# A two-block transformer kernel: the order of the last feed-forward products and of the tile updates behind them

### Which function is being tuned?

```python
def swiglu(x, w_gu, w_down):
    gate, up = jnp.split(x @ w_gu, 2, axis=-1)
    return (jax.nn.silu(gate) * up) @ w_down

def hybrid_layer(h, ...):
    h = h + 0.5 * rmsnorm(swiglu(rmsnorm(h, norm_g[0]), ffn1_gu, ffn1_down), norm_g[1])
    z = rmsnorm(h, norm_g[2]) @ w_in
...
    h = h + rmsnorm(mixed, norm_g[3])
    h = h + 0.5 * rmsnorm(swiglu(rmsnorm(h, norm_g[4]), ffn2_gu, ffn2_down), norm_g[5])
    gate = jax.nn.sigmoid(rmsnorm(h, norm_g[6]) @ ple_gate)
    h = h + rmsnorm((p_i @ ple_proj) * gate, norm_g[7])
    return h
```

### What does the change do?

The seventh products of units 6, 7 and 8 are held back and made behind the last unit's third product. The release of the ring slot that holds the down weights of unit 7 moves with them. VectorE now scales and updates the first tile before it takes the sums of the second. As the seventh product of unit 8 reads the arena at 4096 to 4608, the first scaled half moves to `row_sums[2]`, which is free there.

```diff
-        tail_gained = [arena[:, 4096:4608], tail_p1, arena[:, 4608:5120], tail_u4]
+        tail_gained = [row_sums[2], tail_p1, arena[:, 4608:5120], tail_u4]
...
                 v_.tensor_tensor(half(xn, 1), PS[:, 1, :], tail_u4, ALU.add).then_inc(S.y_made, 1)
                 gained(0)
+                settle()
+                gained(1)
+                mean_square(0)
+                updated(0)
                 dve.wait_ge(S.y_parts, 6 * m + 5)
                 v_.tensor_tensor(tail_u3, PS[:, 3, :], tail_u2, ALU.add)
                 settle()
-                gained(1)
-                mean_square(0)
                 v_.tensor_tensor(half(xn, 3), PS[:, 2, :], tail_u3, ALU.add).then_inc(S.y_made, 1)
                 dve.wait_ge(S.y_parts, 6 * m + 6)
                 v_.tensor_tensor(half(xn, 2), PS[:, 6, :], tail_u3, ALU.add).then_inc(S.y_made, 1)
-                updated(0)
+                settle()
                 gained(3)
                 gained(2)
                 mean_square(1)
...
+                KEPT = range(FF_UNITS - 5, FF_UNITS - 2)
...
                     last = down(d, 1)
                     done = emptied(2 * FF_UNITS + d - 1)
-                    if done is not None:
+                    if done is not None and d - 1 not in KEPT:
                         last.then_inc(unit_free[(u0 + done) % SLOTS], 1)
                     down(d, 2)
                     down(d, 3)
                     down(d, 5)
                     down(d, 6)
-                    down(d, 7)
+                    if d not in KEPT:
+                        down(d, 7)
                     down(d, 4).then_inc(S.down_done, 1)
...
                 down(FF_UNITS - 1, 3).then_inc(S.y_parts, 1)
+                for d in KEPT:
+                    last = down(d, 7)
+                    done = emptied(2 * FF_UNITS + d)
+                    if done is not None:
+                        last.then_inc(unit_free[(u0 + done) % SLOTS], 1)
                 down(FF_UNITS - 2, 7)
                 down(FF_UNITS - 1, 7).then_inc(S.y_parts, 1)
                 down(FF_UNITS - 2, 4)
                 down(FF_UNITS - 1, 4).then_inc(S.y_parts, 1)
```

### Where does the old version spend its time?

One profiled execution on the slowest core, in us unless ns is written; L12 is line 12 of the kernel. 1 busy time (PEld: TensorE's weight loads), 2 busy tenths in 40 slices (PEclk: granted clock), 3 DMA queues, 4 the chain that ended last, 5 costly groups with the idle time before them and its releaser, 6 DMA issues.

```text
span 2414.2 us, 28201 instructions
## 1 busy us (share of the span) xinstructions
PE 2198.2 (91%) x10664; PEld 1323.8 (55%) x10664; DVE 1080.8 (45%) x2079; ACT 382.7 (16%) x911; POOL 55.3 (2%) x95
## 2 busy tenths in 40 slices
PE   7999999999999999999999998888989987777776
PEld 6875548854886555884485543433437543222222
DVE  5665646655666665666322533333333342222222
ACT  1211232102210232110301100000013310000001
POOL 2100000000100000000000000000000000000000
PEclk9999999999999999999999999999999999888888
DMA  9452426532944344444472799999993299999997
GB/s 336 161 192 87 156 64 200 200 119 87 303 158 156 111 138 135 158 156 144 133 261 105 301 400 421 422 422 422 422 414 129 97 408 421 422 422 422 422 422 313
DMA packets 209293, 619.16 MB, mean 256 GB/s; under 512 B 15229, under 2 KB 120518, under 8 KB 161078
## 3 DMA queue, kind: packets, MB, share of 16 engines
q1 hardware_dynamic: 202144, 610.25, 65.6%
q0 software_dynamic: 1600, 5.06, 0.6%
q10 hardware_dynamic: 5462, 2.67, 0.4%
HBM read 616.89 MB, written 1.05 MB: 256 GB/s over the span
## 4 chain that ended last, share of the span: by engine, by line
PE 67%; DMA 24%; DVE 3%; SPq 2%; ACT 1%; issue 1%; DVEq 0%; POOL 0%; POOLq 0%; ACTq 0%
DMA ring<-expert_parts 23%; PE PS L2621 22%; PE PS L2691 11%; PE PS L1699 7%; PE PS L1603 4%; PE PS L2788 3%; PE PS L2742 3%; PE PS L2939 2%; PE PS L1655 2%; SPq L1034 1%; PE PS L783 1%; PE PS L1183 1%; PE PS L2771 1%; PE PS L1715 1%; PE PS L1674 1%
## 5 line engine op out<-in xcount | busy, mean ns | idle before, releaser
L1699 PE MATMUL PS<-ring,arena 128*32 128x512 f32 x1984 | 275.9, 708 | 135.5 <-DMA ring<-expert_parts 133.8
L1699 PEld LDWEIGHTS PS<-ring,arena 128*32 128x32 f32 x1984 | 69.0, 126 | 334.1 <-issue 169.3
L2621 PE MATMUL PS<-ring,xT 128*128 128x256 f32 x1056 | 244.8, 381 | 3.9 <-ACT xT L1910 3.5
L2621 PEld LDWEIGHTS PS<-ring,xT 128*128 128x128 f32 x1056 | 201.1, 191 | 32.1 <-ACT xT L1910 4.8
L1655 PEld LDWEIGHTS PS<-arena,xn 128*128 128x128 f32 x1280 | 168.7, 189 | 61.7 <-issue 35.0
L1655 PE MATMUL PS<-arena,xn 128*128 128x128 f32 x1280 | 198.1, 292 | 0.2 <-DVE arena L1405 0.2
L1508 DVE TENSOR_TENSOR h<-h,PS 128x1024 f32<-128x1024 f32 (+1 forms) x75 | 91.4, 1219 | 193.5 <-PE PS L1674 193.5
L2621 PE MATMUL PS<-arena,xn 128*128 128x256 f32 x704 | 166.0, 380 | 0.0
L2691 PE MATMUL PS<-ring,arena 128*128 128x512 f32 x352 | 164.8, 592 | 0.0
L1674 PE MATMUL PS<-arena 128*128 128x512 f32 (+1 forms) x300 | 145.5, 608 | 1.8 <-DVE h L1508 1.8
L1715 PE MATMUL PS<-ring,arena 128*32 128x512 f32 x1024 | 118.2, 601 | 25.4 <-ACT arena L1314 21.7
(11 more groups left out here) (421 smaller groups left out, 2602.8 us busy)
## 6 DMA issues: line engine op xcount, KB each, us to landing
ring<-expert_parts SPq DMA_DIRECT2D x368, 1024.0 KB, 16.7
ring<-ffn_gate_up SPq DMA_DIRECT2D x88, 1024.0 KB, 10.1
ring<-ffn_down SPq DMA_DIRECT2D x44, 1024.0 KB, 7.3
ring<-w_in SPq DMA_DIRECT2D x16, 768.0 KB, 5.3
ring<-conv_w_in SPq DMA_DIRECT2D x12, 1024.0 KB, 12.2
ring<-expert_parts SPq DMA_DIRECT2D x16, 512.0 KB, 10.6
ring<-w_out_rows SPq DMA_DIRECT2D x8, 768.0 KB, 6.7
ring<-ple_gate SPq DMA_DIRECT2D x8, 768.0 KB, 5.6
```

What stands on the lines that cost most here:

```text
L1699: last = mm(PS[BLK * j:BLK * (j + 1), 2, :], lhsT=xgT[:, k, j * BLK:(j + 1) * BLK], rhs=ahead_row(j, k) if is_ahead and half == 0 else gu[ ...
L2621: last = mm(out, lhsT=a[:, k, :], rhs=b[:, 256 * k:256 * (k + 1)], start=k == 0, stop=k == 3)
```

### What were the times without the change?

| | |
|---|---|
| median of 3 runs | 2422.71 us |
| lowest and highest | 2417.3, 2423.08 us |
| time of the profiled execution | 2415.97 us |
| its span | 2414.2 us |
| mean granted TensorE clock | 0.966 |
| TensorE matmul busy | 2198.2 us (91%) |
| VectorE busy | 1080.8 us (45%) |
| ScalarE busy | 382.7 us (16%) |
| TensorE in the chain that ended last | 67% |
| DMA in that chain | 24% |
| down products (L2691), TensorE busy | 164.8 + 127.0 us |

### What happened to the run time?

Run time stayed within half a per cent, down by 0.19%.

| | before | after |
|---|---|---|
| median of 20 runs | 2419.47 us | 2415.02 us |
| lowest to highest | 2416.93 to 2423.85 | 2409.24 to 2419.12 |
| time of the profiled execution | 2415.97 us | 2417.79 us |
| its span | 2414.2 us | 2415.9 us |
| mean granted clock | 0.966 | 0.966 |

The ratio is 0.9981, with a 95% interval of 0.9975 to 0.9987: the kernel became faster by 4.6 us (3.1 to 6.0). The three runs of before that stood ahead of the prediction had a median 3.2 us above that of the twenty.

What follows compares the result with a forecast made beforehand. At each feed-forward's end the chain of waits was taken to run through VectorE's updates of h, with TensorE idle 2.00 us. Mixer entries 2.4, gate entries 1.8 and clock 0.6 sum to 4.8 us less: 2418 us, between 2412 and 2424.

Steps and rivals of the forecast that it cites:

- the two kinds of entry: Starts of the stages after the four feed-forwards: 2.4 us forecast for two mixer entries, 1.8 us for two gate entries.
- the clock: First layer's mixer entry: products at granted clock 0.50 may speed up, 1.2 us with chance one half, counted as 0.6 us.
- That both parts are needed: Ends of the feed-forwards: the first tile's update must end under the held products, requiring held products and VectorE's new order.
- The mixer entry: From a feed-forward's end into the mixer: ScalarE's copies start about 1.0 us earlier; 1.2 us taken for each of two.
- The gate entry: From a feed-forward's end into the gate: 0.61 us wait and 0.28 us stretch in the turn to win, 0.9 us twice.
- The slot released about 13 us later: Weight ring: one slot's load, 5 to 6 us long, is issued later but should stay hidden.
- The forecast way to a slower kernel: Four feed-forward ends: if the later load were not hidden, each waits some 3 us for weights, 2435 us; slower 0.06.

### Why was the prediction right, and the term that missed?

The prediction was 2418 us against 2422.71 before, 4.8 us less, and within 0.3%. Measured were 2415.02 us against 2419.47, and 0.9981 (0.9975 to 0.9987), which is 4.6 us less. Both times lie some 3 us below the forecast ones, as the three runs known then were high. The forecast difference came true, but one of its terms was wrong and two were a little small: the two kinds of entry were forecast to bring 4.2 us and brought 4.8, the clock was forecast to bring 0.6 us and took about 0.2 away. That these errors nearly cancel is luck.

**The cause of the gain.** The first tile's update and scalings left the path behind the last down product, because three products, moved behind the first tile's last sum, now cover them. That path is the one that TensorE waits on at each entry of the next stage. From the last down product to the first product of the next dense stage, at full clock, a mixer entry went from 8.40 to 7.07 us and a gate entry from 10.01 to 8.95 us; twice 1.33 and twice 1.06 are 4.8 us. The whole stretch from the first layer's down products to the last gate's product shows the same: 1002.0 us in both executions of the kernel before and 997.2 or 997.3 us in all three of the changed one, once the stretches at the lower clock are taken off.

- **That both parts are needed was assumed, and held.** With only the products held back, VectorE stood 2.73 us before the seventh product's sum, and the kernel took 1.0004 of the time before (0.9995 to 1.0013). With only VectorE's order changed it took 1.0021 (1.0012 to 1.003): the second tile's sums queued behind the first tile's update, and ScalarE's copies of the turned tile started 3.80 us behind the last product (2.70 before, 1.40 with the change).
- **The mixer entry: 1.2 us forecast, 1.33 us measured.** The prediction put ScalarE's copies 1.0 us earlier, since its squares stand before them; they came 1.3 us earlier, as the squares themselves ended 1.50 us behind the last product and not 1.87. The second tile's update was forecast 1.6 us earlier against the last product and came 1.7 us earlier (2.91 us in place of 4.60). With two products held back these were 2.08 and 3.59 us: 0.68 us worse for one product of 0.86 us fewer.
- **The gate entry: 0.9 us forecast, 1.06 us measured.** Both turns run without a break. With two products held back it was 8.95 us as well, so the third product pays at the mixers alone.
- **The slot released about 13 us later costs nothing.** The ring slot's loads were issued at 222.74 in place of 208.37 us, in an execution that ran 1.5 us later, and TensorE waited for none of the ring's loads at the mixer, nor was the gate longer. The forecast way to a slower kernel did not occur.
- **The clock: this step failed.** The prediction gave 0.6 us for it: half a chance that one stretch at the lower clock, at the first mixer entry, goes and brings 1.2 us. In four executions with the old mixer ends (the kernel before twice, the gates' ends alone changed, the held products alone) that entry was low in all four (9.35 to 9.59 us in place of 8.40) and the second layer's in two (10.08 us), 1.9 us on average in sum; in the four with the new ends (the changed kernel three times, the mixers' ends alone changed) none of the eight entries was. But the prediction read the clock at the entry alone. The attention, some 90 us behind it, where TensorE stands idle for 2.05 us in either kernel, was low in six of eight passes with the new ends and in one of eight with the old, at 1.6 us each: 2.5 against 0.4 us per execution. So 1.9 us more than the schedule were won and about 2.1 us lost again. A third place, the first products of the second layer's first feed-forward, was low in two of four executions of either kind and adds nothing. 4.8 + 1.9 - 2.1 is 4.6 us, the measured difference; with so few executions that closeness is partly luck.

That the clock term cancelled is a count of eight executions, not a mechanism shown. What is shown: the low stretch in the second layer's attention is not tied to the change, for the same changed kernel had it in one of three executions. For the first layer, where all four executions with the new ends had it and one of four with the old, it is open, and so is why a low entry and a low attention seldom came together: over all ten executions one of ten passes behind a low entry had a low attention, and six of ten behind an entry at full clock. The Trainium skill, in "TensorE: Matmul & The Clock Gate", section "Part 1: The HAM clock gate", says that the clock gate's activity window runs freely and doesn't reset when a kernel starts, so that the same kernel meets it at another phase each time; the second layer's attention in the three executions of the changed kernel (96.03, 94.41 and 94.40 us) and its mixer entry with the old ends (8.40 or 10.08 us) agree with that; the first layer's old entry, low in all four executions, does not show it.

One profiled execution each would have misled. That of the changed kernel was 1.8 us longer than that of before, while twenty runs of each showed it 4.6 us shorter. It had both low stretches of the attention, and 2.7 us more arose behind the last gate entry, mostly in the second block, which the change doesn't touch.

### What carries over to other kernels?

To shorten the path behind a stage's last matmul, look for two things at once: a piece of the other engines' work whose inputs are ready early, and matmuls with an accumulator of their own that can be put behind those inputs. Either alone gained nothing here or cost 5 us. Measure such a change from the last matmul of the stage to the first of the next, in several executions, and count the stretches at the lower clock apart: each was worth 1.0 to 1.7 us here, as much as the gain of one entry.

### What did the runs show of the hardware that was not expected?

- At the mixer entry 0.7 us of idle time went with a change of the clock: with a wait of 1.47 us ahead of the first values (1.97 us for eight products) all eight entries took 7.06 or 7.07 us, and with one of 2.16 us both entries of the one execution had the eight products at a lower clock, in 3.59 and 3.45 us. The eight turns of 1.09 us ahead of the wait were the same in both.
- Idle time and what follows aren't one to one: with the old ends (2.0 us idle, the turn, then 0.7 us idle) the second layer's entry was low in two of four executions, and the same 2.05 us of idle time in the attention was followed by a lower clock in seven of twenty passes.
- Two loads of the ring, 2 MB each, that were issued some 4 us apart (17 us before) moved at 389 to 397 GB/s (405 GB/s before, with one load under way) and delayed nothing that TensorE waited on.
